# Dilated attention by pairs of heads, upper and lower queries in turn

**Trace summary.** How to read it: one execution, slowest core, us unless ns; L and a number is a source line. 1 busy time by engine, 2 the same in 40 slices (tenths; PEclk the granted TensorE clock), 3 DMA queues, 4 the chain that set the end, 5 groups by cost and what they waited for, 6 DMA issues and landing times.

```text
span 2252.1 us, 29743 instructions
## 1 busy us (share of the span) xinstructions
PE 2215.1 (98%) x11764; PEld 1877.9 (83%) x11764; DVE 1480.0 (66%) x2065; ACT 1198.8 (53%) x1821; POOL 235.1 (10%) x243
## 2 busy tenths in 40 slices
PE   9999999999999999999999999998999999999999
PEld 9878888988888878889878888777888888798887
DVE  6645766897556667667645756786665898465665
ACT  5555544757445645455555544665445565455443
POOL 0000100562000011000000100012000000162000
PEclk9999999999999999999999999999999999899999
DMA  7544656614555436555534755524655666302553
GB/s 257 181 137 150 199 187 187 178 57 144 193 193 177 150 112 208 187 187 180 185 131 150 201 191 195 173 94 128 204 187 172 205 171 188 112 1 94 190 192 123
DMA packets 201817, 368.95 MB, mean 164 GB/s; under 512 B 6975, under 2 KB 142527, under 8 KB 201680
## 3 DMA queue, kind: packets, MB, share of 16 engines
q1 hardware_dynamic: 198064, 358.70, 48.8%
q0 software_dynamic: 3616, 8.35, 2.2%
HBM read 365.97 MB, written 1.05 MB: 163 GB/s over the span
## 4 chain that ended last, share of the span: by engine, by line
PE 91%; DVE 4%; ACT 2%; POOL 1%; DMA 1%; issue 1%; SPq 0%; DVEq 0%; ACTq 0%
PE PS L670 47%; PE PS L805 14%; PE PS L789 6%; PE PS L802 6%; PE PS L840 2%; PE PS L999 2%; PE PS L1382 2%; PE PS L920 1%; PE PS L1351 1%; DVE wlo L2029 1%; PE PS L847 1%; PE PS L1090 1%; PE PS L804 1%; POOL wlo L2931 1%; ACT whi L1445 1%
## 5 line engine op out<-in xcount | busy, mean ns | idle before, releaser
L2029 DVE TENSOR_TENSOR wlo<-raw,whi 128x1024 fp32r<-128x1024 f32 x658 | 791.1, 1228 | 191.9 <-ACT whi L1445 191.0
L1445 ACT ACTIVATE whi<-raw 128x1024 fp32r<-128x1024 f32 x680 | 699.5, 1054 | 369.0 <-PE PS L670 306.4
L670 PE MATMUL PS<-whi,U 128*128 128x512 f32 x1728 | 484.8, 397 | 6.8 <-DVE U L2800 1.5
L805 PE MATMUL PS<-U,whi 128*128 128x512 f32 x1344 | 474.4, 397 | 0.0
L670 PEld LDWEIGHTS PS<-whi,U 128*128 128x128 f32 x1728 | 322.7, 189 | 81.6 <-issue 14.0
L802 PE MATMUL PS<-U,wlo 128*128 128x256 f32 x1176 | 330.0, 281 | 0.0
L805 PEld LDWEIGHTS PS<-U,whi 128*128 128x128 f32 x1344 | 247.0, 188 | 48.5
L2148 DVE TENSOR_TENSOR AR<-PS,AR 128x512 f32<-128x512 f32 x96 | 66.3, 691 | 309.4 <-ACT AR L1531 309.4
L670 PE MATMUL PS<-wlo,U 128*128 128x512 f32 x864 | 268.4, 392 | 0.0
L670 PE MATMUL PS<-whi,fH 128*128 128x512 f32 x824 | 255.8, 392 | 0.9 <-DVE fL L2286 0.9
L670 PE MATMUL PS<-wlo,fH 128*128 128x512 f32 x824 | 253.9, 389 | 0.0
(11 more groups left out here) (341 smaller groups left out, 2451.0 us busy)
## 6 DMA issues: line engine op xcount, KB each, us to landing
raw<-in_mlp_w_up SPq DMA_DIRECT2D x64, 1024.0 KB, 5.6
raw<-in_mlp_w_down SPq DMA_DIRECT2D x64, 1024.0 KB, 5.0
raw<-in_ret_w_in SPq DMA_DIRECT2D x48, 1024.0 KB, 5.2
raw<-in_m_w_up SPq DMA_DIRECT2D x32, 1024.0 KB, 5.5
raw<-in_m_w_down SPq DMA_DIRECT2D x32, 1024.0 KB, 5.0
raw<-in_kv_w SPq DMA_DIRECT2D x24, 1024.0 KB, 5.2
raw<-in_ret_w_out SPq DMA_DIRECT2D x16, 1024.0 KB, 4.9
raw<-in_gla_w_in SPq DMA_DIRECT2D x12, 1024.0 KB, 5.1
```

The source lines that it names most:

```text
L670: mm = e.matmul(bank(b + nb), a, w[:, nb * 512:(nb + 1) * 512], start=(begins and n < 2), stop=(ends and n >= 4))
L805: mm = e.matmul(o, w_h[:, k, :], U[:, k, :, :, :], start=(k == 0), stop=(k == 7))
L1445: e.activation(split_half(whi, i, x), raw_halves(i)[x], ACT.Copy).then_inc(HI.tick((i, x)), 1)
L2029: e.tensor_tensor(split_half(wlo, i, x), a, split_half(whi, i, x).bitcast(F32), ALU.subtract).then_inc(LO.tick((i, x)), 1)
```

**Starting point.**

- time, median of 3 runs: 2253.29 us (2253.16 to 2256.02)
- the profiled execution's own time: 2253.92 us
- its span: 2252.1 us
- TensorE busy (matmul): 2215.1 us, 98%
- VectorE, ScalarE, GpSimd busy: 1480.0, 1198.8, 235.1 us
- TensorE's share of the chain that ended last: 91%
- of it the value products of this stage (L1382): 2%

**Reference program.**

```python
DIL_GROUPS = ((128, 1), (512, 4), (2048, 16))          # window, dilation
def dilated_mixer(x, norm_gain, w_q, q_gain, w_o, k_sh, v_sh, cos, sin):
    ...                                                  # q, k: normed, rotated; (B, S, 3, 16, 64)
    for g, (window, dilation) in enumerate(DIL_GROUPS):
        o_g, lse_g = dilated_group_attention(q[:, :, g], k_sh[:, :, g], v_sh[:, :, g], window, dilation)
        outs.append(o_g)
        lses.append(lse_g)
    wts = jax.nn.softmax(jnp.stack(lses, axis=0), axis=0)
    o = jnp.sum(wts[..., None] * jnp.stack(outs, axis=0), axis=0)
    return o.astype(x.dtype).reshape(B, S, H * D) @ w_o
```

**Patch.** Heads are taken in pairs (j, with c for the head of the pair), and each pair in two steps, u = 1 (upper queries, 768 scores for each head) and u = 0 (lower queries, 384 scores). Scores of the two heads alternate between partitions 0 to 63 and 64 to 127, and go to banks 4 and 5 and banks 6 and 7. The value product takes the 64 value columns of one head and writes its 64 partitions, and the two heads alternate in that too; one copy for a pair reads it out. The mask addition, the maxima, the transposed copy and the reciprocals work on both heads at once. GpSimd scales the probabilities of upper queries alone, VectorE those of lower queries. The scores of the first pair, their mask, and the exponentials and reciprocals of its upper queries are issued inside the ninth product.

```diff
+            p.prb = [[], [xn_flat[:, 0:1536], take(1536)]]
+            p.prb[0] = [take(768) for _ in range(2)]
+            p.prb = [[a.rearrange("p (c n) -> p c n", c=2) for a in b] for b in p.prb]
+            p.masks = [take(384), side[:, 0:768]]
+            p.pTs = [[a.rearrange("p c n -> p (c n)") for a in p.prb[0]], [side[:, 768:2304]] * 2]
...
+        def l_value_bank(j):
+            return 3 if j < 7 else 7
...
 (TensorE)
+                    if (n, c) == (8, 1):
+                        scores(0, 1)
+                    if (n, c) == (8, 2):
+                        scores(0, 0)
+                def scores(j, u):
+                    if (j, u) == (0, 1):
+                        e.wait_ge(*HTC[S, 5, 3])
+                    else:
+                        e.wait_ge(*(MASKED[S, j, 1] if u == 0 else MASKED[S, j - 1, 0]))
+                    w = 128 + 128 * u
+                    for g in range(3):
+                        for c in range(2):
+                            po, o = 64 * c, 2048 + c * 1024 + g * w
+                            mm = e.matmul(PS[:, o:o + w], p.q_all[po:po + 64, g, j, 128 * u:128 * u + 128], p.kT[g][po:po + 64, j, 0:w],
+                                          start=True, stop=True)
+                    mm.then_inc(SCORE.tick((S, j, u)), 1)
+                def turn(j, u):
+                    pp, w = p.prb[u][j % 2], 384 + 384 * u
+                    if (j, u) == (0, 1):
+                        e.wait_ge(*LV[2, 1])
+                    else:
+                        e.wait_ge(*(PCOPY[S, j, 1] if u == 0 else PCOPY[S, j - 1, 0]))
+                    for c in range(2):
+                        e.wait_ge(*(LPR[j, u, c] if u else LRC[j, u]))
+                        for i in range(w // 128):
+                            o = c * w + i * 128
+                            tr = e.transpose(PS[:, o:o + 128], pp[:, c, i * 128:i * 128 + 128], ident[:, :])
+                    tr.then_inc(PTURN.tick((S, j, u)), 1)
+                def values(j, u):
+                    pT, w, o = p.pTs[u][j % 2], 384 + 384 * u, l_value_bank(j) * 512 + 128 * u
+                    e.wait_ge(*PCOPY[S, j, u])
+                    if u == 1:
+                        e.wait_ge(*(LV[2, 1] if j == 0 else LOL[j - 1] if j < 7 else MASKED[S, 7, 0]))
+                    blocks = [(g, s) for g in range(3) for s in range(1 + u)]
+                    for i, (g, s) in enumerate(blocks):
+                        for c in range(2):
+                            po, m = 64 * c, c * w + g * 128 * (1 + u) + s * 128
+                            mm = e.matmul(PS[po:po + 64, o:o + 128], p.v[g][:, s, j * 128 + po:j * 128 + po + 64], pT[:, m:m + 128],
+                                          start=(i == 0), stop=(i == len(blocks) - 1), skip_group_check=True)
+                    mm.then_inc(VALUE.tick((S, j, u)), 1)
...
+                scores(1, 1)
+                scores(1, 0)
+                for j in range(8):
+                    turn(j, 1)
+                    if j < 6:
+                        scores(j + 2, 1)
+                    turn(j, 0)
+                    values(j, 1)
+                    values(j, 0)
+                    if j < 6:
+                        scores(j + 2, 0)
...
 (ScalarE)
+                def exps(j, u):
+                    sm, at = p.prb[u][j % 2], 128 + 4 * (j % 2) + 2 * u
+                    e.wait_ge(*MAXED[S, j, u])
+                    for c in range(2):
+                        e.activation(sm[:, c, :], sm[:, c, :], ACT.Exp, bias=st[:, at + c:at + c + 1],
+                                     accum_out=st[:, at + 8 + c:at + 9 + c]).then_inc(EXPED.tick((S, j, u, c)), 1)
+                def turned(j, u):
+                    e.wait_ge(*PTURN[S, j, u])
+                    if u == 1 and j > 0:
+                        e.wait_ge(*VALUE[S, j - 1, 1])
+                    e.activation(p.pTs[u][j % 2], PS[:, 0:768 + 768 * u], ACT.Copy).then_inc(PCOPY.tick((S, j, u)), 1)
+                def output(j):
+                    ...
+                    e.activation(U[:, j, :, 0, :], PS[:, o:o + 256].rearrange("p (t n) -> p t n", t=2), ACT.Copy).then_inc(LOH.tick(j), 1)
...
+                exps(0, 0)
+                exps(1, 1)
+                for j in range(8):
+                    turned(j, 1)
+                    if j < 7:
+                        exps(j + 1, 0)
+                    turned(j, 0)
+                    output(j)
+                    if j < 6:
+                        exps(j + 2, 1)
...
 (VectorE)
+                def mask(j, u):
+                    sm, w, at = p.prb[u][j % 2], 384 + 384 * u, 128 + 4 * (j % 2) + 2 * u
+                    e.wait_ge(*SCORE[S, j, u])
+                    if j > 1:
+                        e.wait_ge(*(PTURN[S, j - 2, 1] if u else VALUE[S, j - 2, 0]))
+                    x = PS[:, 2048:4096].rearrange("p (c n) -> p c n", c=2)[:, :, 0:w]
+                    e.tensor_tensor(sm, x, p.masks[u].unsqueeze(1).to_broadcast([128, 2, w]), ALU.add).then_inc(MASKED.tick((S, j, u)), 1)
+                    e.wait_ge(*MASKED[S, j, u])
+                    e.tensor_reduce(st[:, at:at + 2], sm, AX.X, ALU.max, negate=True).then_inc(MAXED.tick((S, j, u)), 1)
+                def divisors(j, u):
+                    sm, at = p.prb[u][j % 2], 144 + 4 * (j % 2) + 2 * u
+                    e.wait_ge(*EXPED[S, j, u, 1])
+                    ins = e.reciprocal(st[:, at:at + 2], st[:, at - 8:at - 6])
+                    if u == 0:
+                        own(ins)
+                        settle()
+                        for c in range(2):
+                            ins = e.tensor_scalar(sm[:, c, :], sm[:, c, :], st[:, at + c:at + c + 1], None, ALU.mult)
+                    ins.then_inc(LRC.tick((j, u)), 1)
...
+                    elif n == 8:
+                        lo_of(c0 + 4 * n, 2)
+                        e.wait_ge(*s_dil_mask[2])
+                        mask(0, 1)
+                        lo_of(c0 + 4 * n + 2, 2)
+                        mask(0, 0)
+                        divisors(0, 1)
...
+                mask(1, 1)
+                divisors(0, 0)
+                mask(1, 0)
+                divisors(1, 1)
+                for j in range(8):
+                    if j < 6:
+                        mask(j + 2, 1)
+                    if j < 7:
+                        divisors(j + 1, 0)
+                    if j < 6:
+                        mask(j + 2, 0)
+                    output(j)
+                    if j < 6:
+                        divisors(j + 2, 1)
...
 (GpSimd)
+                for j in range(8):
+                    sm, at = p.prb[1][j % 2], 146 + 4 * (j % 2)
+                    e.wait_ge(*LRC[j, 1])
+                    for c in range(2):
+                        e.tensor_scalar(sm[:, c, :], sm[:, c, :], st[:, at + c:at + c + 1], None,
+                                        ALU.mult).then_inc(LPR.tick((j, 1, c)), 1)
```

More of the change, by code:

```diff
@@ L489, in place_dil @@
             xn_flat = xn[:, :, :].rearrange("p a n -> p (a n)")
-            p.prb = [take(1152) for _ in range(2)] + [xn_flat[:, 0:1152]]
-            p.pTs = [take(1152), side[:, 1152:2304]]
-            p.mask = side[:, 0:1152]
+            p.prb = [[], [xn_flat[:, 0:1536], take(1536)]]
[3 more added lines that the diff above has]
+            p.pTs = [[a.rearrange("p c n -> p (c n)") for a in p.prb[0]], [side[:, 768:2304]] * 2]
             return p
@@ L629, in program @@
         a_parts = [(DIFF, hp, c, s) for hp in range(8) for c in range(2) for s in range(2)]
[L630 to L634, removed]
+        l_rows = [(j, u) for j in range(8) for u in (1, 0)]
+        l_units = [(DIL, j, u) for j, u in l_rows]
+        l_parts = [(DIL, j, u, c) for j, u in l_rows for c in range(2)]
+        heads = [(DIFF, hp) for hp in range(8)] + l_units
+        SCORE = Event(sem("s_scores"), [(DIFF,) + k for k in a_heads] + l_units)
+        MASKED = Event(sem("s_masked"), [(DIFF, hp) for hp in range(8)] + l_units)
+        MAXED = Event(sem("s_max"), a_maxes + l_units)
         EXPED = Event(sem("s_exp"), a_parts + l_parts)
@@ L653, in program @@
         L_GROUPS = [("q", g) for g in range(3)] + [("k", g) for g in range(3)] + [("v", g) for g in range(3)]
[L654 to L657, removed]
+        def l_value_bank(j):
+            return 3 if j < 7 else 7
+        LRC = Event(sem("s_dil_sum_r"), l_rows)
+        LPR = Event(sem("s_dil_probs"), [k + (c,) for k in l_rows if k[1] for c in range(2)])
+        LOH = Event(sem("s_dil_o_hi"), range(8))
+        LOL = Event(sem("s_dil_o_lo"), range(8))
         def u_ap(k, tt):
@@ new lines, in pe_dil @@
+                scores(1, 0)
[8 more added lines that the diff above has]
+                        scores(j + 2, 0)
+                gemm_a((S, "y"), c0 + 36, 4, u_ap, (0, 2), fresh=lambda k, tt: [LOL[k]],
+                       free=([PCOPY[S, 7, 0]], [PCOPY[S, 7, 0], LOL[6]]), ends=False)
@@ L1400, in pe_program @@
```

(46 more changed lines are left out.)

**After the run.** Faster: a run takes 1.6% less time than it did.

The kernel takes 2218.12 us (median of 4 runs, 2217.44 to 2218.70) against 2253.51 us for the kernel before, taken beside it: 35.4 us less, a ratio of 0.984 with a 95% interval of 0.9824 to 0.9855. The forecast was 2221 us.

The account below looks back on a forecast made before the run. TensorE was taken as the bound before the change, VectorE after it. Six full pairs 48 us, last two 9, filling 5, draining 1 and 3 of scores make about 66 against 100.0; less 2 for stalls, 32 gained: 2221 us, between 2212 and 2236.

Parts of the forecast that it names:

- Two half arrays work at once, each kind of product takes half: Dilated attention on TensorE: scores and values each take half, a pair needing 2.2 us for scores and 2.1 for values.
- The predicted load of TensorE: Per pair of heads: 2.2 us scores, 2.1 values, 2.1 transposes, with changes of the array's division about 7, instead of 10.7.
- VectorE then sets the pace, at about 8 us a pair: Steady part of dilated attention: VectorE's 6.5 us, about 0.9 for scaling, plus waits for scores make about 8 us a pair.
- The share for the scaling: VectorE's extra work per pair for scaling taken over from GpSimd, estimated at about 0.9 us.
- the old work: VectorE's existing work per pair, taken from its busy 39.64 of 65 us times 10.7: 6.5 us.
- The waits: VectorE's waits per pair for scores, whose single place in PSUM orders them; about 0.6 us within the 8.
- The last two pairs take 9 us, draining 1: End of the attention stage: the last two pairs, without new scores, take 9 us, and draining 1.
- The first softmax hides under the ninth product, filling 5 us, and 2 us of stalls in that product: Start of the stage: filling shrinks to 5 us as the first softmax hides; 2 us of gain held back for stalls.
- 66 us for the stage, 32 us gained: Whole stage: about 66 us against 100.0, a gain of 34, less 2 held back for stalls, so 32.
- the six full pairs: Steady part of the stage: six full pairs at about 8 us each make 48 us.
- the scores inside the product: Scores issued inside the ninth product, put at 3 us within the 66.
- The way to be slower, halves that don't overlap, at 2261 us: Halves don't overlap, division changes add 2 us to each pair's 10.7, stage takes 108 us, kernel 2261; slower given 0.03.

**Why the prediction came out right, and where its steps were off.**

The main cause is the overlap of half arrays on TensorE. The change issues products of two heads in turn, scores on the two halves of rows and values on the two halves of columns. With all scores put on one half of the rows and all values on 128 columns, and the rest of the change kept, the kernel took 2246.53 instead of 2218.12 us: 28.4 of the 35.4 us that the change brings are gone, and a pair takes 10.60 us again, against 10.68 before and 7.27 after. Up to 3.0 of the 28.4 us are TensorE's clock, which fell to 0.50 in the filling of that run, so at least 25 are the overlap. The rest of the gain lies in the filling of the stage: an earlier start, and a clock that no longer falls there.

- *Two half arrays work at once, each kind of product takes half.* Right. From start to start the scores of a pair went from 4.30 to 2.37 us and the values from about 4.2 to 2.12. It could be read in the old trace because two earlier stages alternate halves already, though their rows say less than half: from start to start eight row records took 0.86 us against 1.43, and six column records 1.01 against 1.40, the last two of them one after the other. The predicted load of TensorE, about 7 us a pair with the changes of the array's division (whole, halves of rows, halves of columns), is 6.8: scores 1.50 and 0.87, values 2.12, transposes 0.80 and 1.53 (1.98 less the wait of 0.45). The Trainium skill states the mechanism in "TensorEngine Tiling (Array Packing)", Key Properties: different tiles of the array can load weights and multiply in parallel, and changing the division drains the engine. The trace agrees with both: in turn, nearly twice as many products start in the same time (24 in 1.36 us against 9 in 0.92 on one half alone), and the weight loads stand idle 0.33 us before the transposes that follow scores of upper queries, and 0.17 before products on halves of columns.
- *VectorE then sets the pace, at about 8 us a pair.* The mechanism was right, the term too long by 0.7 us: the pair takes 7.27, of which VectorE is busy for 6.89 and waits 0.28 for scores. The share for the scaling was right (0.75 to 1.09 us against 0.9). Too high was above all the old work, 6.5 us at the rate of two single heads: done for both heads at once it takes 5.8 (6.89 less 1.09). The waits came to 0.38 us against about 0.6. When VectorE's scaling was done twice, a pair took 0.92 us more, so it does set the pace.
- *The last two pairs take 9 us, draining 1.* This step was wrong: together they took 13.4. Without scores of later pairs to fill the time, TensorE waits for the copy out of PSUM (1.71 and 1.54 us) and for the last upper probabilities, which GpSimd scales in 4.57 us while TensorE has nothing else left to do (1.01 us). The predicted 9 us are about TensorE's own work there, 9.12 by the trace; the chain through three engines was left out.
- *The first softmax hides under the ninth product, filling 5 us, and 2 us of stalls in that product.* The filling took 4.3 us from the end of the product to the first transposes; no stall shows, the product grew by 2.8 us, 2.4 of them scores and 0.45 the changes of division around them. Moving that start behind the product again cost 4.8 us, about 1.4 of them by a granted clock of 0.50. The clock had no place in the prediction. In the kernel before, it stood at 0.50 for 14.38 us of the filling, behind waits of 1.52 and 1.74 us, which cost up to 7.2 us; after the change it stayed at 1.00, but in five of the six kernels that differ from it by one edit it fell to 0.50 somewhere in this stage. That it held was not foreseen.
- *66 us for the stage, 32 us gained.* It took 61.6 us and 2.4 inside the ninth product, 64.0, and 35.4 were gained. Filling took 4.3 us (predicted 5), the six full pairs 44.0 (48), the last two with the draining 13.4 (10), the scores inside the product 2.4 (3). By the trace, 27.2 come from the pace (16 x 5.34 = 85.4 for sixteen heads against 8 x 7.27 = 58.2) and 8.8 from filling and draining (14.6 against 64.0 - 58.2 = 5.8), where the old clock makes up to 7.2; of the 0.6 us that this is too much, 0.45 went into the ninth product. The full pairs that were put 4.0 us too high and the last two that were put 3.4 too low made up for each other, which is luck.
- *The way to be slower, halves that don't overlap, at 2261 us.* The kernel without overlap took 2246.53, so that case is not slower than before: its pair took 10.60 us and not 12.7, and the shorter filling stayed. It changes only between halves of rows and the whole array, which adds nothing that shows in the pair; halves of columns without overlap were not run.

What stays open: scores and values were not put on the whole array one by one, so how the 28.4 us divide between rows and columns is not measured. Issuing the scores head by head cost 5.4 us, the values 4.0, both 10.6, but in those orders part of the overlap remained (2.03 us for twelve score records against 1.50 alternating and 2.80 alone). Why the clock held in the filling after the change and fell in most of the edited kernels is open too.

**What to carry to other kernels.**

Before packing small products onto half arrays, look in the trace for a stage that alternates halves already and compare it from start to start with one that doesn't; then alternate product by product, as grouping by half gives back part of it. Once TensorE's share is halved, the pace is set by the loop of the next engine through any single-buffered place, here VectorE's mask addition and the scores (6.89 us of work and 0.38 of waits); cost that loop. Price the last items of a pipelined stage as a chain through all engines. Look at the granted clock of a stage's filling before its time is put down to waits alone: here up to 7.2 of 14.6 us were the clock.

**What the runs showed of the hardware that was not expected.**

- Products on the other half start before the ones ahead of them have ended even when they are not issued in turn: grouped by head, 36 value records took 3.04 us, against 2.12 in turn and 4.12 on 128 columns. The first products of the lower queries started before the last ones of the upper queries, which were issued ahead of them.
- Two heads' value products overlapped although both wrote the same PSUM bank, at different partitions (2.12 us for 36 records).
- VectorE's two scalings of 128x384 took 0.75 us when GpSimd's scaling had ended, 1.09 when it ran on for the first 0.5 us of them, and 1.31 when it ran throughout. The mask additions from PSUM stayed at 1.76 us beside it. In the kernel after the change and the six that differ from it by one edit, a scaling that began more than 1.5 us into one of GpSimd's 2.2 us instructions ended 0.21 us behind the end of that instruction; one that began 1.2 us into it took 0.42 us, as without GpSimd. The Trainium skill, "SBUF — State Buffer", Who interferes with whom, says that operations of this kind can contend with GpSimd for a pair of ports, and that the one that comes second waits. The trace agrees that they contend, and that the late ones wait (0.76 us instead of 0.42); the one that began 1.2 us into GpSimd's instruction did not wait.
- With VectorE's scaling done twice, TensorE waited 0.20, 1.26 and 1.54 us before the last half pair, the granted clock fell to 0.50 (the 1.2 GHz level) and the work took 5.5 us; after the change alone it waited 1.01 and 1.54 us there, and the same work took 2.9. Half a microsecond more of waiting stood beside 2.6 us of lost clock.
